# RWKV-7 in couples of head pairs on 8 cores: another order of work between one couple of head pairs and the next

## What was changed

For couples after the first: values are projected piece by piece among r and the key norms (on two banks of their own); the key norms have three sets of buffers in place of two; each quarter of the group norm has statistics of its own, two squares buffers, two bonus buffers and four outputs, and the quarters' steps stand at other places of each engine's order; the gate projection, the transposes and the product of the couple before stand in the rounds -5 to -2 of the next couple, with the gate as u(1 + tanh(u/2)) where the transposes bring the factor 0.5 with a halved identity, and one more scalar-tensor-tensor per piece on VectorE. The bonus multiplies both columns of `RKB` (the weight and the rest of its rounding) in one matmul and adds them in a reduce. Keys stay where they were (`KLATE` is False). The last couple's norm, after the rounds of c = 3, keeps its order. Cut to its core:

```diff
+    KTS = [[T512[0][:], T512[1][:], T512[2][:]]] + [[E[:, a + 512 * k:a + 512 * k + 512] for k in range(3)] for a in (7168, 4352)]
...
+    def sqg(c, t4):
+        return E[:, 9216:10240] if c == 3 else E[:, 1024 * (t4 % 2):1024 * (t4 % 2) + 1024]
+
+    def bvg(c, t4):
+        a = 10240 if c == 3 else (2048, 9216)[t4 % 2]
+        return E[:, a:a + 1024]
+
+    def xnb(c, t4):
+        a = (6144, 6656)[t4 % 2] if c == 3 else (6144, 6656, 3072, 3584)[t4]
+        return eb(a, 512).rearrange("p (k a v) -> p k a v", k=8, a=2)
+
+    def gs(c, t4, k):
+        return GST[:, 16 * k:16 * k + 16] if c == 3 else E[:, 4096 + 64 * t4 + 16 * k:4112 + 64 * t4 + 16 * k]
+
+    def gs64(c, t4, k):
+        return bass.AP(GST, 16 * k, [[64, 128], [1, 16], [0, 64]]) if c == 3 else bass.AP(E, 4096 + 64 * t4 + 16 * k, [[NE, 128], [1, 16], [0, 64]])
+
...
-    def pe_proj_krkk(pe, c):
-        n = 0
-        for p in range(2):
+    def pe_kp(pe, c, n):
+        p, t4 = n // 4, n % 4
+        if t4 == 0:
             pe.wait_ge('dma', 'wk', c, p)
-            for t4 in range(4):
-                pe_col(pe, RB[n % 6], WKS[p], t4, ('act', 'k', c, p, t4), 'kp', c, p, t4)
-                n += 1
-        for p in range(2):
-            pe.wait_ge('dma', 'wk', c, 2 + p)
-            for t4 in range(4):
-                pe_col(pe, RB[n % 6], WKS[2 + p], t4, ('act', 'r', c, p, t4), 'rp', c, p, t4)
-                n += 1
-                i = 4 * p + t4
-                pe.wait_ge('act', 'kt1', c, i)
-                claim(pe, RB[n % 6], ('dve', 'kt2', c, i))
-                mm(pe, PS[RB[n % 6]][:], BDm, KTS[i % 2][1], True, True).then_inc(*pe.tick('kk', c, i))
-                n += 1
-
+        pe_col(pe, kbank(c, n), WKS[p], t4, ('act', 'k', c, p, t4), 'kp', c, p, t4)
+
+    def pe_proj_rkv(pe, c):
+        for i in range(8):
+            p, t4 = i // 4, i % 4
+            if t4 == 0:
+                pe.wait_ge('dma', 'wk', c, 2 + p)
+            pe_col(pe, KBANK['r', p, t4], WKS[2 + p], t4, ('act', 'r', c, p, t4), 'rp', c, p, t4)
+            pe.wait_ge('act', 'kt1', c, i)
+            bank = KBANK['kk', p, t4]
+            claim(pe, bank, ('dve', 'kt2', c, i))
+            mm(pe, PS[bank][:], BDm, KTS[i % 3][1], True, True).then_inc(*pe.tick('kk', c, i))
+            if i:
+                pe_vp(pe, c, i - 1)
+        pe_vp(pe, c, 7)
+
+    VPB = [1, 2]
+    KLATE, ENDIN = False, True
     KBANK = {}
...
+    def pe_vp(pe, c, g):
+        if g == 0:
+            for s in (4, 5):
+                pe.wait_ge('dma', 'wk', c, s)
+        bank = VPB[g % 2]
+        claim(pe, bank, (evac(g), 'v', c, g))
+        for q in range(4):
+            t0 = (4 * g + q) * 64
+            for k in range(8):
+                for h in range(2):
+                    m = mm(pe, PS[bank][hs(h), q * 128:(q + 1) * 128], HT[:, k, t0:t0 + 64], WKS[4 + h][:, k, :], k == 0, k == 7)
...
-                    o = 4 * a + 2 * q + p
-                    for k in range(2):
-                        for h in range(2):
-                            x = mm(pe, PS[GB][hs(h), o:o + 1], PRB[hs(h), 2 * a + p, q * 64:(q + 1) * 64],
-                                   RKB[hs(h), 8 * k + 2 * c + p:8 * k + 2 * c + p + 1], k == 0, k == 1)
+                    o = 2 * (4 * a + 2 * q + p)
+                    jj = 2 * (2 * c + p)
+                    for h in range(2):
+                        x = mm(pe, PS[GB][hs(h), o:o + 2], PRB[hs(h), 2 * a + p, q * 64:(q + 1) * 64], RKB[hs(h), jj:jj + 2], True, True)
...
+    def pe_zt(pe, c, i):
+        t4, p = i // 2, i % 2
+        if i < 2:
+            pe.wait_ge('dma', 'wk', c, 6 + p)
+        pe_col(pe, 1, WKS[6 + p], t4, ('dve', 'sz2', c, i), 'zp', c, i)
+        if p == 0:
+            pe.wait_ge('dve', 'xn', c, t4)
+        claim(pe, 2, ('dve', 'wy', c, i))
+        for q in range(8):
+            for h in range(2):
+                m = mm(pe, PS[2][hs(h), q * 64:(q + 1) * 64], xnb(c, t4)[hs(h), q, p, :], HID[hs(h), :], True, True)
+        m.then_inc(*pe.tick('tr', c, i))
+
+    def ends(c, m):
+        return (2 * m + 10, 2 * m + 11) if c and ENDIN and -5 <= m < -1 else ()
+
+    def keys(c, m):
+        return (2 * m - 24, 2 * m - 23) if KLATE and c < 3 and m >= 12 else ()
 
...
-            pe_proj_krkk(pe, c)
-            pe_end(pe, c - 1) if c else None
-            pe_proj_v(pe, c)
+            if c == 0 or not KLATE:
+                for n in range(8):
+                    pe_kp(pe, c, n)
+            pe_proj_rkv(pe, c)
+            if c and not ENDIN:
+                for i in range(8):
+                    pe_zt(pe, c - 1, i)
             for m in range(-5, 16):
                 pe_pair(pe, c, m)
+                for i in ends(c, m):
+                    pe_zt(pe, c - 1, i)
+                for n in keys(c, m):
+                    pe_kp(pe, c + 1, n)
 
     FTO = (0, 1, 3, 2, 4, 5, 6, 7)
 
...
+    def act_zt(act, c, i):
+        act.wait_ge('pe', 'zp', c, i)
+        if i >= 2:
+            act.wait_ge('dve', 'wy', c, i - 2)
+        else:
+            act.wait_ge('pool', 'kkf', c + 1, 7)
+        act.h.activation(out=SZF[i % 2], in_=PS[1][:], func=ACT.Tanh, scale=0.5).then_inc(*act.tick('sz', c, i))
...
+                if c and i in (0, 1, 3, 5):
+                    act_gn_sq(act, c - 1, (0, 1, 3, 5).index(i))
                 act_norm_kk(act, c, i - 1) if i else None
-                if c:
-                    act_gn_sq(act, c - 1, i // 2) if i % 2 == 0 else act_gn_rs(act, c - 1, i // 2)
+                if c and i in (1, 2, 4, 6):
...
+    def dve_zt(dve, c, i):
+        t4, p = i // 2, i % 2
+        dve.wait_ge('act', 'sz', c, i)
+        stt(dve, SZF[i % 2], SZF[i % 2], 1.0, PS[1][:], ALU.add, ALU.mult).then_inc(*dve.tick('sz2', c, i))
+        dve.wait_ge('pe', 'tr', c, i)
+        dve.wait_ge('pool', 'pr', c, 15)
+        dve.wait_ge('dve', 'sz2', c, i)
+        dve.wait_ge('pool', 'hlb')
+        stt(dve, OB[:, 2 * c + p, tsl[t4]], PS[2][:], vcol(V_LB, 2 * c + p), SZF[i % 2], ALU.add, ALU.mult).then_inc(*dve.tick('wy', c, i))
...
-                if c and i % 2 == 0:
-                    dve_gn_a(dve, c - 1, i // 2)
+                if c and i in (0, 1, 3, 5):
+                    dve_gn_a(dve, c - 1, (0, 1, 3, 5).index(i))
                 dve_kt2(dve, c, i)
                 dve_kt0(dve, c, i + 2) if i < 6 else None
-                if c and i % 2 == 1:
-                    dve_gn_b(dve, c - 1, i // 2) if i < 5 else None
-            if c:
+                if c and i in (2, 4, 6, 7):
+                    dve_gn_b(dve, c - 1, (2, 4, 6, 7).index(i))
+                dve_v(dve, c, i - 1) if i and i % 2 == 0 else None
+            dve_v(dve, c, 7)
+            if c and not ENDIN:
                 for i in range(8):
-                    if i in (2, 4):
-                        dve_gn_b(dve, c - 1, i // 2 + 1)
-                    dve_wy(dve, c - 1, i)
-            dve_v(dve, c)
+                    dve_zt(dve, c - 1, i)
             for m in range(-5, 16):
                 dve_pair(dve, c, m)
+                for i in ends(c, m):
+                    dve_zt(dve, c - 1, i)
 
     def pool_kkf(pool, c, i):
         p, t4 = i // 4, i % 4
...
-        if m < 8:
-            if m == 0 and c:
-                dve.wait_ge('pool', 'bv', c - 1, 3)
-            dve.h.tensor_copy(out=b8, in_=s8).then_inc(*dve.tick('bon', c, m))
-        else:
-            dve.wait_ge('dve', 'bon', c, 15 - m)
-            tt(dve, b8, b8, s8, ALU.add).then_inc(*dve.tick('bon', c, m))
+        if m == 0 and c:
+            dve.wait_ge('pool', 'bv', c - 1, 3)
+        dve.h.tensor_reduce(out=b8, in_=PS[GB][:, 0:16].rearrange("p (a k s) -> p a k s", a=2, k=4), axis=AX.X, op=ALU.add).then_inc(*dve.tick('bon', c, m))
...
+            if m % 2:
+                e.wait_ge('dve', 'wy', c - 1, 3 if m == 1 else 7)
+            e.wait_ge('pool', 'kkf', c, 7)
...
+            if c:
+                pool_bv(pool, c - 1, 0)
+                pool_bv(pool, c - 1, 1)
             for i in range(8):
                 pool_kkf(pool, c, i)
-                if c and i % 2 == 1:
-                    pool_gn(pool, c - 1, i // 2)
+                if c and i in (1, 2, 4, 6):
+                    pool_gsc(pool, c - 1, (1, 2, 4, 6).index(i))
+                if c and i in (3, 5):
+                    pool_bv(pool, c - 1, 2 + i // 5)
             for s in range(6 if c < 3 else 0):
                 pool_wk(pool, c + 1, s)
-            for s in (6, 7) if c else ():
-                pool_wk(pool, c, s)
             for m in range(-5, 16):
                 pool_pair(pool, c, m)
+                if c and m == -1:
+                    pool_wk(pool, c, 6)
+                    pool_wk(pool, c, 7)
                 if c < 3 and m == 12:
                     pool_w2(pool, c + 1)
             pool_out(pool, c, 7)
```

More of the change, by code:

```diff
@@ L234, in program @@
     BWT = T512[3][:].bitcast(BF16)
[L235 to L239, removed]
+    HID = BWT[:, 896:960]
```

(81 more changed lines are left out.)

86 lines of the change are left out of this document (44 added, 42 removed).

## What the kernel has to compute

```python
u, gb, gc, zc, r, k, v, zw = jnp.split(h @ w_in, EVEN_SPLITS, axis=-1)
...
kk = heads(kf * k_k)
kk = kk / jnp.maximum(jnp.sqrt(jnp.sum(kk * kk, axis=-1, keepdims=True)), 1e-12)
...
o, s_fin = _wkv7_scan(...)          # both directions
o = _unorient(o)
mu = jnp.mean(o, axis=-1, keepdims=True)
var = jnp.mean(jnp.square(o - mu), axis=-1, keepdims=True)
gn = ((o - mu) * lax.rsqrt(var + GN_EPS)).reshape(b, t, WKV_W) * ln_w + ln_b
bonus = jnp.sum(rh[None] * k_mod * r_k, axis=(0, -1))[..., None] * vh
o_wkv = (gn + bonus.reshape(b, t, WKV_W)) * jax.nn.silu(zw.astype(f32))
y = jnp.concatenate([o_conv, o_wkv.astype(h.dtype)], axis=-1) @ w_out
```

## The kernel as it stood

| what | us |
| --- | --- |
| median of 3 runs | 2295.86 (2290.39 to 2296.18) |
| the profiled execution, its time | 2290.97 |
| its span, slowest core (core 4); the cores | 2289.3; 2274.0 to 2289.3 |
| PE busy | 1798.8 (79%) |
| DVE busy | 1388.3 (61%) |
| ACT busy | 1002.1 (44%) |
| POOL busy | 955.3 (42%) |
| the chain that ended last, by engine | PE 57%, DVE 15%, issue 12%, ACT 7%, POOL 5% |

### Profiler output for the unedited kernel

How to read it: one execution, slowest core, us unless ns; L and a number is a source line. 1 busy time by engine, 2 the same in 40 slices (tenths; PEclk the granted TensorE clock), 3 DMA queues, 4 the chain that set the end, 5 groups by cost and what they waited for, 6 DMA issues and landing times.

```text
span 2289.3 us, 79522 instructions; the slowest of 8 cores (2274.0 to 2289.3 us)
## 1 busy us (share of the span) xinstructions
PE 1798.8 (79%) x33312; PEld 1141.6 (50%) x33312; DVE 1388.3 (61%) x2232; ACT 1002.1 (44%) x1906; POOL 955.3 (42%) x926
## 2 busy tenths in 40 slices
PE   1589999878887578888757888767888759899665
PEld 0244444357665245666425667624667634344332
DVE  1576643248984438897255889544898744424565
ACT  2432220426664334665432566433466533445553
POOL 0333332156662227675134666322776533211320
PEclk9989999969997887998877899789699969999778
DMA  9445526020000020000002000000000045210202
GB/s 259 126 118 131 121 53 182 14 29 6 9 9 15 0 33 12 9 9 14 6 0 42 6 9 9 13 3 14 3 9 9 11 107 140 37 38 19 65 19 83
DMA packets 45704, 102.53 MB, mean 45 GB/s; under 512 B 4196, under 2 KB 16868, under 8 KB 43560
## 3 DMA queue, kind: packets, MB, share of 16 engines
q1 hardware_dynamic: 29064, 66.44, 9.1%
q0 software_dynamic: 16288, 31.00, 8.5%
HBM read 107.45 MB, written 20.97 MB: 56 GB/s over the span
## 4 chain that ended last, share of the span: by engine, by line
PE 57%; DVE 15%; issue 12%; ACT 7%; POOL 5%; DMA 3%; DVEq 0%; SPq 0%; ACTq 0%; POOLq 0%
PE ps L305 57%; DVE E L322 5%; DVE E L319 3%; DMA E<-ada 3%; POOL E L319 3%; POOL G L319 2%; DVE G L319 2%; ACT E L309 1%; ACT E L310 1%; DVE G L322 1%; DVE T L316 1%; ACT T L1022 1%; DVE GST L1141 0%; ACT E L1754 0%; DVE FT L322 0%
## 5 line engine op out<-in xcount | busy, mean ns | idle before, releaser
L305 PE MATMUL ps<-E 64*64 64x64 bf16 (+1 forms) x18556 | 577.1, 207 | 157.2 <-issue 44.5
L305 PEld LDWEIGHTS ps<-E 64*64 64x64 bf16 x18556 | 487.2, 118 | 254.1 <-issue 235.7
L309 ACT ACTIVATE E<-ps 128x512 bf16<-128x512 f32 (+2 forms) x744 | 404.3, 568 | 389.6 <-PE ps L305 385.2
L305 PE MATMUL ps<-HT,E 128*128 128x512 bf16 (+1 forms) x1312 | 290.1, 383 | 24.4 <-ACT E L309 13.4
L319 DVE TENSOR_TENSOR E<-ps,CB 128x512 bf16<-128x512 f32 x336 | 225.7, 683 | 66.3 <-PE ps L305 65.8
L319 POOL TENSOR_TENSOR E<-E,ID 128x512 bf16<-128x512 bf16 x128 | 156.3, 1221 | 232.9 <-DVE E L319 213.7
L305 PE MATMUL ps<-G,E 64*64 64x64 bf16 (+2 forms) x3516 | 235.0, 210 | 11.5 <-issue 4.8
L305 PE MATMUL ps<-HT,G 128*128 128x512 bf16 x832 | 217.1, 418 | 16.0 <-ACT E L1000 16.0
L305 PEld LDWEIGHTS ps<-HT,E 128*128 128x128 bf16 (+1 forms) x1312 | 128.7, 99 | 183.6 <-issue 34.7
L305 PEld LDWEIGHTS ps<-G,E 64*64 64x64 bf16 (+1 forms) x3516 | 182.1, 117 | 42.7 <-issue 35.1
L305 PEld LDWEIGHTS ps<-HT,G 128*128 128x128 bf16 x832 | 85.7, 106 | 143.5 <-issue 72.1
(11 more groups left out here) (199 smaller groups left out, 2891.2 us busy)
## 6 DMA issues: line engine op xcount, KB each, us to landing
E<-ada SPq DMA_DIRECT2D x48, 512.0 KB, 5.6
G<-xT SPq DMA_DIRECT2D x8, 1024.0 KB, 22.4
E<-ewt POOLq DMA_DIRECT2D x32, 256.0 KB, 7.3
x<-G SPq DMA_DIRECT2D x32, 256.0 KB, 2.1
G<-ewt POOLq DMA_DIRECT2D x32, 256.0 KB, 6.0
E<-ewout POOLq DMA_DIRECT2D x2, 2048.0 KB, 17.3
o_wkv<-E SPq DMA_DIRECT2D x32, 128.0 KB, 1.7
G<-x SPq DMA_DIRECT2D x4, 1024.0 KB, 22.1
```

Source lines behind the costliest of these rows:

```text
L305: return pe.h.matmul(out, lhsT, rhs, start=start, stop=stop)
L309: return act.h.activation(out=out, in_=in_, func=ACT.Copy)
```

## Expected

The group norm's serial chain was taken to hold the boundary, and DVE's and PE's work to bound it once broken. 2296 - 105 (three boundaries) - 15 (bonus) + 15 (clock) = 2191 us; predicted 2190, range 2145 to 2235 us.

## Timing with the edit

The kernel now needs 3.0% less time.

The changed kernel took 2224.28 us (median of 4 runs, 2217.18 to 2232.31) against 2294.62 us for the kernel before (4 runs): a ratio of 0.9697, 95% interval 0.9658 to 0.9736, so about 70 us less. In some executions one die has a lower granted clock and the time is some per cent longer; ratios and their intervals are of the others alone.

A forecast was written before the change was run, and what follows sets the result against it.

The forecast's parts named there:

- 12 of the 28 us of moved work would be hidden: Filling rounds: of the 28 us of gate, transposes and product moved into them, 12 us were taken as hidden.
- The front part: Boundary between couples: r, key norms and v together were to take 46 us where 69 stood, 23 us less.
- one serial chain: Group norm at the boundary: its quarters, one after the other, set the length of the 49 us of r and norms.
- The pieces moved into the filling rounds: Gate, transposes and product, 28 us, move into rounds with DVE and PE already well filled, adding 8 DVE passes; 12 us hidden.
- The danger named in the forecast as the way to a slower kernel: Filling rounds: in-order queue waits stretch them by more than the front saves, 30 us a boundary, about 2310 us; slower 0.03.
- three boundaries: Boundaries between couples: 35 us saved at each of three, 105 us in all.
- The bonus: Bonus matmuls: 1024 of 2048 dropped, 31 us of PE at some 0.03 us each, perhaps half on the path: 15 us saved.
- The clock: PE's granted clock: denser work may cost some of it, 0.50 just behind the boundary; 15 us taken back.

## Afterwards

### Why the prediction was right, and where its sum was not

The forecast was 2190 us, 2145 to 2235, and the time was 2224.28 us, inside the range, with 70 us saved where about 105 were forecast. The direction and the main gain were right; the biggest step that missed was that 12 of the 28 us of moved work would be hidden. That the time lies inside the range is in part luck: it holds 16.4 us from the first couple that the sum did not have, and without them it would be 2241 us, outside.

**The front part: right.** The forecast read the group norm's quarters as one serial chain, with no engine full, and took r, key norms, gate, transposes and v together from 97 to 46 us. Measured on the same core, between the boundary's own marks, it is 98.2 to 49.0 us. Of these 49 us, 21.2 are gate, transposes and product, which only moved away; r, key norms and v went from 76.9 to 49.0, 28 us where 23 were forecast. VectorE was busy there for 38.4 us and PE for 40.3, where 36 and 40.4 were forecast. Three parts of the change made it, and each was taken away in a run: v put back behind the key norms lengthened each front part by 13.6 us; the norm's old order and single buffers, on top of that, by another 18.7; and two sets of key-norm buffers in place of three, with v among the norms, by 20.3. These don't add up, since they lean on one another. The third set of buffers was no term of the forecast, which named only the norm's own buffers and v. The main cause of the measured gain is this front part, 141.1 us less in the three of them (medians of the cores).

**The pieces moved into the filling rounds: this step failed.** The forecast let the rounds hide 12 of 28 us, so that each boundary would pay 16; VectorE and PE were idle there for 4 us of every 20. They hid nothing, and each boundary paid 30. The filling steps grew from 157.5 to 248.1 us in the three couples, 30 us each, and with the gate, the transposes and the product put back outside the rounds the kernel took 2214.38 us, ratio 0.9722, against 0.9697: the same time within the intervals, with 29.8 us for the eight pieces standing alone. The size of the pieces was off too: the forecast's 28 us were a window that held the first 6.5 us of v, the pieces themselves took 21.2 us in the kernel before, and 29.8 in their new form, in which one bank serves all gate projections and each waits 1.3 us for one more pass of VectorE. The reasons for the 30 us inside the rounds are measured apart. A third is order: a single bank for both gate projections of a round (5.9 us for each couple came back with a second bank) and VectorE waiting for ScalarE's tanh ahead of the next round's work (5.3 us more with a second bank for the transposes and the products taken a round later, and the ratio 0.9584). Two thirds, 20 us for each couple, remain as PE's own matmuls, some 4.5 of them because the granted clock was 0.72 where it had been 0.81: PE is then busy for 61.4 of 74.0 us, with 12.6 us idle, where it was idle for 11.9 us without the pieces. So PE's idle time in these rounds was left as it was by work put at a round's end; that it is gaps between dependent steps fits this, but no run took it apart. The danger named in the forecast as the way to a slower kernel, waits of the in-order queues in these rounds for the tanh and the product, was real, but only 11 of the 30 us a couple were such waits; that the sum of waits and work is the 30 us that it named is luck. The kernel is faster all the same because the front part gave 47 us.

The Trainium skill, "Perfetto Trace Analysis", section "Optimization Strategy", suggests interleaving stretches whose most-contended engines differ. Here interleaving helped for v, which wants PE (busy for 16.3 of 19.9 us), among the key norms, where PE had 25.2 us of waits for the squares. It did not help for the end pieces, which went into rounds in which PE was busy for 39.9 of 51.4 us already.

**The first couple: missing from the sum.** Its rounds start 16.4 us earlier. The forecast counted three boundaries, but v goes among the key norms in the first couple as well, and the third set serves it too: with v behind the norms its rounds started 3.2 us later again, with two sets (and the old bonus) 1.0 us, so either of the two alone brings most of it.

**The bonus: its size stays open.** The forecast gave 15 us for 1024 matmuls less, half of an issue of 0.03 us each; its own row, 443 in 16.6 us, gives 0.0375, and half of that would be 19 us. With the old bonus put back, together with two sets of key-norm buffers, the steps of the rounds that hold 640 of the 1024 took 8.0 us more than in the changed kernel, but the kernel before, with the old bonus as well, took 1.1 us less than the changed one. Only in the first couple do all kernels agree: 136.3 to 137.0 us with the new bonus, 139.5 and 140.1 with the old, some 3 us.

**The clock: wrong sign over the whole span.** The forecast took back 15 us for denser work. The cores' mean granted clock rose from 0.882 to 0.889 to 0.895 to 0.904. In the stretch of r, norms and v, where PE had stood in long waits, it went from 0.76 to 0.90. What the forecast feared shows in the filling steps once waits are taken out of them: with a second bank for the gate projections the clock there fell from 0.79 to 0.70 in the third couple, PE's idle time fell by 6.5 us, and the steps became only 1.3 us shorter.

Put together: three boundaries gave 141.1 - 90.6 = 50.5 us in place of 105, the first couple 16.4 in place of none, and the bonus and the clock, which cancelled in the forecast, show no net change in the later steps of the rounds (1.1 us more).

### What to carry to other kernels

Break a serial chain where no engine is full, and take its buffers away as reasons to wait all at once: with the third key set or the interleaved v taken back, or the norm's own buffers and order on top of the latter, 14 to 20 us for each front part were lost again each time. Before moving work into another stretch, ask of the engine that will carry it how its idle time there is made: here 12 us of idle time in five rounds took nothing of the matmuls put in a block at the rounds' ends. And look at the form in which the work is moved: on one bank the same pieces took 30 us where they had taken 21. Test such a move by itself, with everything else kept: here the move gained nothing, and the whole gain came from beside it.

### What the runs showed of the hardware that was not expected

- A bonus matmul of two columns has the same recorded length as one of one column (167 ns, median), and leaving out 160 of them in ten steps of the first couple's rounds made these some 3 us shorter, an estimate of 20 ns each. In the five steps before, with 64 fewer, no difference is seen: 53.4 and 53.9 us with the old bonus, 52.7 to 54.3 with the new.
- The clock took back part of a removed wait. Taking waits out of the filling steps did not shorten them by the idle time removed: DVE's 23.8 us of waiting for the tanh in one couple fell to 4.3, PE's idle time from 22.2 to 12.6 us, and PE's busy time rose from 56.9 to 61.4 us with the same matmuls, at a granted clock of 0.72 in place of 0.81. With the second gate bank alone the clock was 0.81 still in the second couple and 0.70 in the third and fourth, and the steps became 7.6, 1.3 and 4.6 us shorter for 6.1, 6.5 and 8.0 us less of PE's idle time.
